# Hybrid decoder step: position rows as an extra column, bias blocks loaded a stage earlier, last rows gated on VectorE, x and y requested ahead of cache pages

**Profile.** The page is one execution under the profiler, slowest core; times in us unless marked ns, Lnnn a source line. Parts: engine busy times, 40 slices in busy tenths (PEclk is TensorE's granted clock), DMA queues, the critical chain, the costliest instruction groups (busy, mean ns, idle before and its releaser), DMA issues. The chain is left out here.

```text
span 1022.4 us, 15599 instructions
## 1 busy us (share of the span) xinstructions
PE 938.9 (92%) x5223; PEld 709.0 (69%) x5223; DVE 501.5 (49%) x1068; ACT 306.9 (30%) x694; POOL 192.5 (19%) x236
## 2 busy tenths in 40 slices
PE   5999999999999989999799698999999995898998
PEld 3676879997768787868488565566665653566785
DVE  4764244446145645340365266776675753373522
ACT  4311032223032423150000455655554732201100
POOL 1222213333002121100153001110101031542000
PEclk9999999999999999999889678999999997989999
DMA  7407520003420013113492420000000043787521
GB/s 250 146 6 173 139 83 1 2 1 107 177 98 1 25 64 112 50 44 105 108 201 71 118 68 21 21 21 22 1 21 21 1 140 129 197 242 251 195 87 46
DMA packets 86140, 91.11 MB, mean 89 GB/s; under 512 B 27885, under 2 KB 63773, under 8 KB 85701
## 3 DMA queue, kind: packets, MB, share of 16 engines
q1 hardware_dynamic: 65682, 71.67, 22.9%
q10 hardware_dynamic: 16700, 9.36, 3.5%
q0 software_dynamic: 3680, 9.10, 3.3%
HBM read 75.51 MB, written 23.49 MB: 97 GB/s over the span
## 5 line engine op out<-in xcount | busy, mean ns | idle before, releaser
L819 PE MATMUL ps<-w_high,x_high 128*128 128x512 f32 (+3 forms) x576 | 225.7, 392 | 4.7 <-DVE w_low L590 2.7
L821 PE MATMUL ps<-w_high,x_low 128*128 128x512 f32 (+3 forms) x576 | 221.1, 384 | 0.0
L820 PE MATMUL ps<-w_low,x_high 128*128 128x512 f32 (+3 forms) x576 | 220.9, 383 | 0.0
L819 PEld LDWEIGHTS ps<-w_high,x_high 128*128 128x128 f32 (+1 forms) x576 | 103.1, 179 | 37.4 <-issue 7.4
L821 PEld LDWEIGHTS ps<-w_high,x_low 128*128 128x128 f32 (+1 forms) x576 | 103.0, 179 | 28.1
L820 PEld LDWEIGHTS ps<-w_low,x_high 128*128 128x128 f32 (+1 forms) x576 | 103.2, 179 | 26.2
L1595 PE MATMUL ps<-k_high,q_stack 128*128 128x512 f32 (+3 forms) x192 | 77.9, 409 | 18.0 <-DVE a_stats L1488 12.3
L384 POOL TENSOR_TENSOR stats<-stats,small 128x8 f32<-128x8 f32 (+3 forms) x35 | 40.8, 1165 | 226.3 <-DVE stats L642 170.9
L1595 PEld LDWEIGHTS ps<-k_high,q_stack 128*128 128x128 f32 x192 | 38.7, 202 | 59.5 <-DVE a_stats L1488 28.5
L1637 PE MATMUL ps<-weights_turned,v_nat 128*64 128x512 f32 x264 | 72.2, 628 | 0.0
L1596 PE MATMUL ps<-k_low,q_stack 128*128 128x512 f32 (+3 forms) x192 | 67.1, 356 | 0.0
(11 more groups left out here) (304 smaller groups left out, 1510.2 us busy)
## 6 DMA issues: line engine op xcount, KB each, us to landing
w_raw<-in_w_in SPq DMA_DIRECT2D x48, 256.0 KB, 4.5
tmp_skew<-tmp_table SPq DMA_DIRECT2D x8, 576.0 KB
w_out_raw<-in_w_out SPq DMA_DIRECT2D x16, 256.0 KB, 3.6
y_rows_in<-tmp_y SPq DMA_DIRECT2D x8, 512.0 KB, 5.2
x_rows<-in_x_prompt SPq DMA_DIRECT2D x8, 512.0 KB, 7.3
out_y_prompt<-out_rows SPq DMA_DIRECT2D x8, 512.0 KB, 5.5
x_tile<-in_x_prompt SPq DMA_DIRECT2D x6, 512.0 KB, 3.5
keys_raw<-in_cache_slc_k SPq DMA_DIRECT2D x36, 64.0 KB, 2.7
```

The source lines that it names most:

```text
L819: nc.tensor.matmul(out, s.xh[:, k, rows], s.wh[:, k, 0:w], start=(k == 0), stop=False)
L820: nc.tensor.matmul(out, s.xh[:, k, rows], s.wl[:, k, 0:w], start=False, stop=False)
L821: ins = nc.tensor.matmul(out, s.xl[:, k, rows], s.wh[:, k, 0:w], start=False, stop=(k == KT - 1))
```

**Timings so far.**

| what | value |
|---|---|
| median of 3 runs | 1022.82 us |
| the profiled execution's own time | 1024.09 us |
| its span in the trace | 1022.4 us |
| TensorE matmul, weight load | 938.9 us (92%), 709.0 us (69%) |
| VectorE, ScalarE, GpSimd | 501.5 us (49%), 306.9 us (30%), 192.5 us (19%) |
| compress stage, attention stage, last stage begin at | 502 us, 568 us, 855 us |
| last tile of y in the attention stage: GpSimd's sum, its gate, SyncE's store request begin at | 848.95, 850.29, 851.58 us |
| TensorE's last matmul of the attention stage ends at | 847.92 us |
| TensorE's granted clock, 568 to 574 and 574 to 580 us | 0.50, 0.50 |
| the same, 855 to 865 us | 0.50 |
| the same, 885 to 895 and 895 to 905 us | 1.00, 0.66 |
| share of the DMA engines busy, 880 to 885, 885 to 895 and 895 to 905 us | 0.80, 1.0, 0.88 |

**Task.**

```python
def compress(rows, pe, w1, w2):              # 32 rows of keys or values -> one block row
    blocks = rows.reshape(b, nc, CMP_BLOCK, h, d) + pe[None, None, :, None, :]
    flat = blocks.transpose(0, 1, 3, 2, 4).reshape(b, nc, h, CMP_BLOCK * d)
    return jax.nn.silu(flat @ w1) @ w2       # pe is the position part

def attend_shared(q, k, v, dist, valid, rel_bias):
    bias = rel_bias[t5_bucket(dist)]...      # one bias per head and distance
    logits = einsum(q, k) * ATTN_SCALE + bias
    p = masked_softmax(logits, valid)
    ...

def mix_output(x, o_nsa, z_nsa, o_ret, z_ret, ret_gn_g, w_out):
    y_nsa = o_nsa * jax.nn.silu(z_nsa)       # the gate
    y_ret = head_group_norm(o_ret, ret_gn_g) * jax.nn.silu(z_ret)
    return x + jnp.concatenate([y_nsa, y_ret], axis=-1) @ w_out
```

**Patch.** In the compress stage the position rows are no longer added while VectorE empties a bank: they become a last, 289th column of `kcs`, go through the same weights, and their product is added as the bias of the SiLU. Prompt keys are kept without position rows too. Half of the first eight banks (1, 3, 5, 7) are emptied by ScalarE, which for that issues its later page loads afterwards; the two memsets of the weights come after the first banks and not ahead of them. The block values `cv_blocks` are copied by VectorE in 4 pieces where ScalarE did it in 8. `bias_full` has another order (column block, head, column), lies at another place, and its two nearest blocks are requested by SyncE at the end of the compress stage. In the attention stage the last group's sum and gate are made by VectorE, and the stage no longer waits until the last rows' store has landed; the last stage waits for it where it reads these rows. In the last stage x rows 1 and y rows 2 are requested before the pages of sample 2.

```diff
                         for j in range(2):
-                            own.step(nc.vector.tensor_tensor(
-                                view(s.kct[:, j, 4 * t:4 * t + 1], [1, 4], [32, 32]), view(s.ps[:, 3, P * j:P * j + 1], [32, 4], [1, 32]),
-                                view(pet[:, j, :], [0, 4], [1, 32]), ALU.add))
+                            own.step(nc.vector.tensor_copy(
+                                view(s.kct[:, j, 4 * t:4 * t + 1], [1, 4], [32, 32]), view(s.ps[:, 3, P * j:P * j + 1], [32, 4], [1, 32])))
...
+    s.full = Memory(nc, s.w_region - 4 * TT * H * P).put("bias_full", [P, TT, H, P])
+    s.near_in = nc.alloc_semaphore(name="a_near_in")
     s.w_first = [nc.alloc_semaphore(name=f"o_w_in{k}") for k in range(KT)]
...
+    ALL = NBS + NBP + 1
...
+    by_act = (1, 3, 5, 7)
+    kept_a = lambda n: sum(1 for i in range(n) if i in by_act)
+    kept_v = lambda n: n - kept_a(n)
     raw = lambda u: s.raw_a[:, u % SLOTS, :, :] if u % SLOTS < FIRST else raw_b[:, u % SLOTS - FIRST, :, :]
...
                              dram(w1_dram[kv], 0, [HD, HD], [HD * HD, CB], [1, HD])).then_inc(w1_in[kv], 16)
+
+        def kept_at(i):
+
+            b, half = i // 2 % B, i % 2
+            return view(kcs[:, 0, NBP * b + 16 * half:NBP * b + 16 * half + 1], [1, 16], [ALL, CB])
+
+        def bank_of(i):
+            return view(s.ps[:, i % 3, 0:1], [CB, 16], [1, CB])
...
                 load_pages(sp, u, SP_PAGES, raw_in)
+            for j in (TT - 1, TT - 2):
+                sp.dma_start(s.full[:, j, :, :], dram(io["skew"], P - 1 + P * j, [L_FULL, P], [L_SKEW, H], [1, P])).then_inc(s.near_in, 16)
             for a in range(P // CB):
...
             pool.wait_ge(short_set, 1)
-            pool.wait_ge(prompt_kept, 2)
+            pool.wait_ge(prompt_kept, 4)
             nc.gpsimd.memset(s.cv_bd[:], 0.0).then_inc(blocks_set, 1)
...
             load_w1(act, 0, 1)
-            for u in range(FIRST, SLOTS):
+            load_pages(act, FIRST, ACT_PAGES, raw_in)
+            for i in by_act:
+                act.wait_ge(turned, i + 1)
+                nc.scalar.activation(kept_at(i), bank_of(i), ACT.Copy).then_inc(evacuated_a, 1)
+            for u in range(FIRST + 1, SLOTS):
                 load_pages(act, u, ACT_PAGES, raw_in)
...
                 act.wait_ge(first_out, 2 * kv + 2)
-                nc.scalar.activation(hid[:, kv, :], s.ps[:, 4 + kv, 0:NBS + NBP], ACT.Silu).then_inc(silu_out, 1)
+                own.step(nc.scalar.activation(shift[:, kv:kv + 1], s.ps[:, 4 + kv, ALL - 1:ALL], ACT.Copy))
+                own.sync()
+                nc.scalar.activation(hid[:, kv, :], s.ps[:, 4 + kv, 0:NBS + NBP], ACT.Silu, bias=shift[:, kv:kv + 1]).then_inc(silu_out, 1)
                 if kv == 1:
...
                         own.step(nc.scalar.activation(s.cvs[:, j, :], s.ps[:, OUT_BANK[j], 0:KVW], ACT.Copy))
-                    else:
-                        act.wait_ge(blocks_set, 1)
-                        for g in range(G):
-                            for h in range(HKV):
-                                own.step(nc.scalar.activation(s.cv_bd[NBP * g:NBP * g + NBP, h, g, :],
-                                                              s.ps[0:NBP, OUT_BANK[2], HD * h:HD * h + HD], ACT.Copy))
...
                     dve.wait_ge(first_out, 2)
+                nc.vector.tensor_copy(kcs[:, :, ALL - 1:ALL], s.pet[:, kv, :].rearrange("p (i n) -> p i n", n=1)).then_inc(prompt_kept, 1)
                 nc.vector.tensor_copy(kcs[:, :, NBS:NBS + NBP], s.kct[:, kv, :].rearrange("p (i n) -> p i n", i=CB)).then_inc(prompt_kept, 1)
...
                     i = 2 * u + half
+                    if i in by_act:
+                        continue
                     dve.wait_ge(turned, i + 1)
-
-                    nc.vector.tensor_tensor(view(kcs[:, 0, NBP * b + 16 * half:NBP * b + 16 * half + 1], [1, 16], [NBS + NBP, CB]),
-                                            view(s.ps[:, i % 3, 0:1], [CB, 16], [1, CB]),
-                                            view(s.pet[:, kv, 0:1], [0, 16], [1, CB]), ALU.add).then_inc(evacuated, 1)
+                    nc.vector.tensor_copy(kept_at(i), bank_of(i)).then_inc(evacuated, 1)
...
-            for half in range(2):
-                at, off = slice(HD * half, HD * half + HD), HD * (1 - half)
-                nc.vector.memset(w1[at, 0, :, off:off + HD], 0.0).then_inc(cleared, 1)
             for u in range(2 * B):
...
                 evacuate(u)
+                if u < 2:
+                    at, off = slice(HD * u, HD * u + HD), HD * (1 - u)
+                    nc.vector.memset(w1[at, 0, :, off:off + HD], 0.0).then_inc(cleared, 1)
             key_means()
...
             own.step(nc.vector.tensor_tensor(s.ck_l[:], view(s.ps[:, KEYS, 2 * P:2 * P + 1], [P, HKV], [1, NBP]), f32(s.ck_h[:]), ALU.subtract))
+            dve.wait_ge(second_out, 6)
+            dve.wait_ge(blocks_set, 1)
+            for g in range(G):
+                own.step(nc.vector.tensor_copy(s.cv_bd[NBP * g:NBP * g + NBP, :, g, :], s.ps[0:NBP, OUT_BANK[2], 0:KVW].rearrange("p (h d) -> p h d", h=HKV)))
...
                     landed(u)
-                if i >= 3:
-                    pe.wait_ge(evacuated, i - 2)
+                if i >= 3 and i - 3 in by_act:
+                    pe.wait_ge(evacuated_a, kept_a(i - 2))
+                elif i >= 3:
+                    pe.wait_ge(evacuated, kept_v(i - 2))
                 for j in range(4):
...
-                cols = slice(0, NBS // 2) if half == 0 else slice(NBS // 2, NBS + NBP)
+                cols = slice(0, NBS // 2) if half == 0 else slice(NBS // 2, ALL)
                 if half == 0:
...
                 else:
-                    pe.wait_ge(prompt_kept, kv + 1)
-                pe.wait_ge(evacuated, 2 * B * kv + B * (half + 1))
+                    pe.wait_ge(prompt_kept, 2 * (kv + 1))
+                pe.wait_ge(evacuated, kept_v(2 * B * kv + B * (half + 1)))
+                pe.wait_ge(evacuated_a, len(by_act))
                 for i in range(CB):
...
         def _(sp):
-            rows = lambda h, first: io["skew"][bass.ds(h, 1), first:first + P * L_FULL].rearrange("a (p c) -> (a p) c", c=L_FULL)
-            with sp.Fori(0, H) as h:
-                sp.dma_start(full[:, bass.ds(h, 1), NEAR:T].rearrange("p a c -> p (a c)"), rows(h, P - 1 + NEAR)[:, 0:T - NEAR]).then_inc(near_in, 16)
-            with sp.Fori(0, H) as h:
-                sp.dma_start(full[:, bass.ds(h, 1), HALF:NEAR].rearrange("p a c -> p (a c)"), rows(h, P - 1 + HALF)[:, 0:NEAR - HALF]).then_inc(middle_in, 16)
-            with sp.Fori(0, H) as h:
-                sp.dma_start(full[:, bass.ds(h, 1), 0:HALF].rearrange("p a c -> p (a c)"), rows(h, P - 1)[:, 0:HALF]).then_inc(far_in, 16)
+            blocks = lambda j: dram(io["skew"], P - 1 + P * j, [L_FULL, P], [L_SKEW, H], [1, P])
+            for j in (5, 4):
+                sp.dma_start(full[:, j, :, :], blocks(j)).then_inc(middle_in, 16)
+            for j in (3, 2, 1, 0):
+                sp.dma_start(full[:, j, :, :], blocks(j)).then_inc(far_in, 16)
             for t in range(TT):
...
                 sp.dma_start(s.yt[:, t, :], io["y"][P * t:P * t + P, :]).then_inc(s.y_first, 16)
-            sp.wait_ge(y_ready, TT)
-            sp.dma_start(io["y"][T - P:T, 0:512], yt[:, (TT - 1) % 2, :]).then_inc(y_out[(TT - 1) % 2], 16)
+            sp.wait_ge(y_last_ready, 1)
+            sp.dma_start(io["y"][T - P:T, 0:512], yt[:, (TT - 1) % 2, :]).then_inc(s.y_last, 16)
             for b in range(2):
-                sp.wait_ge(y_out[b], 16 * TT // 2)
+                sp.wait_ge(y_out[b], 16 * (TT // 2 - b))
...
                     first_keys(pool, 1)
+                if gi == n_g - 1:
+                    break
                 pool.wait_ge(parted, 3 * t + (2 if br == "f" else 3))
...
                     if P * t == T - NEAR and h == 0 and br == "f":
-                        dve.wait_ge(middle_in, 16 * H)
+                        dve.wait_ge(middle_in, 32)
                     if P * t == HALF and h == 0 and br == "f":
-                        dve.wait_ge(far_in, 16 * H)
-                    nc.vector.tensor_tensor_reduce(out=lg[:, h, 0:P * n], in0=pair[:, 0:P * n], in1=full[:, h, T - P * n:T], scale=-1.0, scalar=-FLOOR,
+                        dve.wait_ge(far_in, 64)
+                    columns = lambda ap: view(ap, [P, n], [1, P])
+                    nc.vector.tensor_tensor_reduce(out=columns(lg[:, h, 0:1]), in0=columns(pair[:, 0:1]), in1=view(full[:, TT - n, h, 0:1], [H * P, n], [1, P]), scale=-1.0, scalar=-FLOOR,
                                                    op0=ALU.add, op1=ALU.min, accum_out=st[:, S_MIN + H * j + h:S_MIN + H * j + h + 1]).then_inc(biased, 1)
...
                 dve.sem_inc(parted, 1)
-
-            dve.wait_ge(near_in, 16 * H)
+                if gi == n_g - 1:
+                    y = yt[:, t % 2, :]
+                    dve.wait_ge(y_added, n_g - 1)
```

(38 more changed lines are left out.)

**Outcome.** The kernel needs nearly the same time, 0.44% less.

| | before | changed |
|---|---|---|
| median of 17 runs each | 1022.97 us (1021.05 to 1028.05) | 1019.5 us (1015.06 to 1023.43) |
| ratio, 95% interval | | 0.9956, 0.9943 to 0.997 |
| the profiled execution, its span | 1024.09 us, 1022.4 us | 1015.06 us, 1013.4 us |
| TensorE's mean granted clock in it | 0.958 | 0.968 |

The change made the kernel 0.44% faster, about 3.5 us by the medians and 4.5 us by the ratio, and not 15.5 us. The profiled execution of the changed kernel is the fastest of its 17, so its span flatters it.

What follows compares the result with a forecast made beforehand. TensorE, 92% busy, was taken to bound the kernel nearly everywhere; gains of 2 + 0.5 + 5 + 3.5 + 4.5 = 15.5 us on its path took 1022.8 to 1007.3 us, predicted as 1007.5 us, range 1001.5 to 1013.5 us.

Steps and rivals of the forecast that it cites:

- a forecast gain of 2.5 us: Compress stage: 2 us at its start from earlier emptied banks and 0.5 us at its end from copies and SiLU.
- Last stage: x requested earlier, 4.5 us net: Last stage: x rows 1 requested right behind the weights' requests remove TensorE's 4.91 us wait; with clock, less 3 us, 4.5 us.
- the 3 us that it let later waits take back: Last stage: DMA engines full from 885 to 905 us, later keys not 5 us earlier; 3 us taken off the gain.
- The clock behind the x gap, 2 to 3 us: Last stage: TensorE's clock, 0.66 over the 10 us behind the gap, should stay higher, worth 2 to 3 us.
- Compress stage, start: faster emptied banks, 2 us: Compress start: TensorE's 3.63 us wait for first banks and later waits of about 2 us shrink; only 2 us counted.
- Attention start: near bias requested a stage earlier, 5 us: Attention start: near bias lands earlier while the DMA engines are idle, so TensorE's 5.51 us idle time yields 5 us.
- Compress stage, end: 0.5 us: Compress end: fewer, larger copies of `cv_blocks` and one more ScalarE step before the SiLU nearly cancel, gaining 0.5 us.
- Attention end: 3.5 us: Attention end, TensorE idle 7.04 us: VectorE's faster sum and gate, and the store's landing off the path, gain 3.5 us.
- The whole attention stage, 5 + 3.5 us: Attention stage: 5 us at its start from the early near bias plus 3.5 us at its end.
- the way to the other side: Last stage limited by transfers, some 3 us lost in compress and attention: 1025 us; chance of slower 0.04.

Runs made afterwards that it cites:

- the second trace: The changed kernel run and profiled once more with nothing changed: 1019.3 us (12 runs), ratio 0.9952 to the kernel before.

**Why the prediction was wrong.**

It forecast 1007.5 us, 15.5 us less; the kernel took 1019.5 us, a ratio of 0.9956 (0.9943 to 0.997) to before. The main cause is that waits were counted as gains although other waits, for transfers or for steps behind them, stood right behind each. In the last stage 4.5 us were forecast: TensorE's waits in the stretch where the wait for x had been came to 6.3 us before and to 6.9 to 8.2 us in six traces after. In the compress stage a forecast gain of 2.5 us became a loss of 4 us, of which 3 us are the price of the near bias requested there. The attention stage gained what was forecast.

- **Last stage: x requested earlier, 4.5 us net.** This step failed, in the 3 us that it let later waits take back. VectorE did lose its 13.32 us wait for x, and TensorE its 4.91 us behind it. In their place, from 30 to 60 us behind the stage's start, TensorE waited 3.4 to 5.0 us for keys in four of six traces with the early request of x and everything else in this stage as changed, and 8.1 and 7.9 us in the other two, where VectorE was held up by the sample state's nine transfers. GpSimd requests these only when all weights are split. In the four traces another 3.2 to 3.3 us came up behind the state's own VectorE steps, which before had cost nothing at this place. Over these six traces (163.3, 170.1, 165.4, 172.9, 167.0, 168.3 us) the stage took 167.8 us on average, against 167.4 us before, and TensorE's waits in it 15.4 us against 14.9 us. By the medians the early request of x may have kept something: with it put back the kernel took 1021.71 us, against 1019.3 us on the same chip, with intervals that overlap. That transfers requested late took the rest was shown by requesting the state's some 25 us earlier, with keys of a later sample behind them: the waits for both were gone, TensorE's waits in the stage fell to 9.7 us, the stage took 161.0 us and the kernel 1014.47 us, a ratio of 0.9903 to the kernel before.
- **The clock behind the x gap, 2 to 3 us.** This term of the same step failed too. The stretch from 40 to 50 us of the last stage had 0.66 before and 0.85 and 0.82 in two traces after. But with it went slower stretches elsewhere: 0.72 from 10 to 20 us behind the start in the second trace, where it was 1.00 before. Over the whole stage the mean granted clock was 0.94 before and 0.93 on average in the six traces.
- **Compress stage, start: faster emptied banks, 2 us.** This step failed. The stage grew from 66.1 to 70.2 and 69.7 us. TensorE waited 3.49 us in place of 3.63 us at the start, since ScalarE came to its first bank only behind two page requests of 3.40 us together, and then 3.42 us for a page that it had not waited for before. With all banks on VectorE that page's wait vanished and the stage still took 71.0 us. The gain could not come, because the issue of page requests sets the earliest end of the stage: GpSimd's last one comes 46.8 us after the start before and 46.9 us after the change, however fast banks are emptied, and the stage ended 17.1 us behind this page's landing already before. When SyncE got four pages of eight, its last request came at 57.8 us and the stage took 76.9 us. 3 us of the loss came from the near bias, in the next point. The Trainium skill, page "Perfetto Trace Analysis", section "What 'DMA-bound' means", names this bound apart from that of the DMA engines: the issuing engine's own sequencer, when its track is solid DMA slices. This case's runs agree in the bound, with 7 us more for one page of eight moved to SyncE, but not in its mark: the slices are not solid, 0.55 us of each 1.15 us on GpSimd and 0.34 us of each 1.1 us on SyncE.
- **Attention start: near bias requested a stage earlier, 5 us.** The wait of 5.51 us did go, but the sentence that the transfer lands "while the DMA engines are idle" was wrong, and its price stood in no term. SyncE requested 1 MB of near bias 1.3 us before GpSimd requested the last page; that page landed 5.7 us after its request and not 2.1 us after it, TensorE waited 2.63 us before the last pages, and the stage ended 4.1 us later than before. With the near bias requested late again the page landed after 2.3 us, the compress stage took 67.2 us and the attention stage 279.3 us, 346.5 us together, against a mean of 347.8 us (70.2 and 277.6) with the early request. By these stages the early request gained nothing; by the medians it gained 2.4 us (1019.3 against 1021.75 us, intervals overlapping). That the new order needs two requests where a loop made eight (1.03 against 6.96 us of SyncE) went with a wait of 3.37 us in place of 5.51 us.
- **Compress stage, end: 0.5 us.** It was not there. VectorE's four copies took 1.22 us against ScalarE's eight in 1.35 us, and TensorE waited 0.43 us for the SiLU behind the extra step; the stretch from the first product of the hidden rows to the attention stage took 14.9 and 14.6 us, against 14.3 us before.
- **Attention end: 3.5 us.** Right in kind, a little large: TensorE's idle time between the stages fell from 7.04 to 4.44 and 4.17 us, 2.6 to 2.9 us.
- **The whole attention stage, 5 + 3.5 us.** It took 286.6 us before and 278.8 and 277.4 us after, 8 to 9 us less, where 8.5 us were forecast. That it fits so well is partly luck: a start 0.5 us better than forecast stands against an end 0.6 to 0.9 us worse.

The forecast had itself named the way to the other side, with a chance of 0.04 for slower: what is won in the last stage before 900 us is waited away on later transfers, and some 3 us are lost in the compress and attention stages. In its mechanism this was nearer for the compress and the last stage than the sum was, though the 3 us came from the near bias ahead of the last page; the gain of the attention stage kept the kernel faster.

What stays open: what the early requests of x and of the near bias are worth to within 2 us; what the state's transfers requested early give with x left where it was; and how far the 7 us by which the last stage of one and the same kernel varies come from the clock. In the two traces of the six where the state's transfers held VectorE, the clock from 10 to 20 us behind the start was 0.72 and their first request came at 29.1 us; in the four others it was 0.92 or 1.00, and the request came at 26.3 to 27.3 us.

**What to carry to other kernels.**

When a transfer that holds an engine is moved forward, read the programs past the wait and ask when each following wait would be fulfilled; the gain is the distance to the next one. Here moving x alone gave 2.4 us by the medians, not clear of noise, where 4.5 us were hoped for, and moving the next transfers too gave some 5 us more. When a transfer is moved into an earlier stage, ask what lands there at that time: 1 MB can hold up a page of 64 KB that ends the stage. Before speeding up the consumer of loaded pages, subtract the stage's start from the starts of the last page requests: if that number does not depend on the consumer, the issue sets the earliest end. An engine that issues requests ahead of its computing is a poor helper at a stage's start: ScalarE came to its first bank only behind 3.40 us of them.

**What the runs showed of the hardware.**

- Dropping the second operand made the emptying of a bank no faster: VectorE's add of 128x512 into `kcs`, with writes 1,152 bytes apart, took 1.05 us, and the plain copy, with writes 1,156 bytes apart, 1.08 us. A copy of the same size into a dense tile took 0.69 us. ScalarE took 1.09 us into `kcs` and 0.59 us into a dense tile. So the emptying into the scattered layout takes 0.4 to 0.5 us more on either engine.
- A page request whose address is read from a table cost GpSimd 1.15 us from one to the next (36 of them in the stage), though the request itself is 0.55 us long. On SyncE it was 1.1 us from one to the next and 0.34 us long.
- Transfers requested shortly before another one delay it, though another engine requested them: a page of 64 KB landed 2.1 us after GpSimd's request in the kernel before, and 5.7 us after it when SyncE had requested 1 MB 1.3 us earlier.
- A loop of eight plain requests on SyncE took 6.96 us, 0.94 us each, where most are 0.34 us long; two requests written out took 1.03 us together.
